# Four GLA output tiles ahead of the last key job in a hybrid encoder block with PEER experts

**Trace summary.** The page is one execution under the profiler, slowest core; times in us unless marked ns, Lnnn a source line. Parts: engine busy times, 40 slices in busy tenths (PEclk is TensorE's granted clock), DMA queues, the critical chain, the costliest instruction groups (busy, mean ns, idle before and its releaser), DMA issues.

```text
span 792.5 us, 6810 instructions; the slowest of 8 cores (784.4 to 792.5 us)
## 1 busy us (share of the span) xinstructions
PE 578.9 (73%) x2678; PEld 313.1 (40%) x2678; DVE 358.8 (45%) x577; ACT 141.9 (18%) x186; POOL 200.0 (25%) x171
## 2 busy tenths in 40 slices
PE   7799999999999999999820446554545545555665
PEld 7587666686787879445310111110101111111111
DVE  2784767353123451544799833334333343343100
ACT  3746474322033220103010100000000000000100
POOL 0110011000000000101548364444443444454200
PEclk9899999999999999999955775657575766565899
DMA  7994845988888349999999999999999999999995
GB/s 146 338 328 162 265 160 166 311 270 290 256 266 279 115 131 313 332 339 341 331 310 332 340 340 331 342 333 336 333 335 334 332 344 336 335 336 341 332 342 198
DMA packets 33298, 231.84 MB, mean 293 GB/s; under 512 B 3745, under 2 KB 3889, under 8 KB 5617
## 3 DMA queue, kind: packets, MB, share of 16 engines
q0 software_dynamic: 19152, 137.37, 51.4%
q1 hardware_dynamic: 13970, 93.86, 36.9%
q10 hardware_dynamic: 144, 0.17, 0.1%
HBM read 230.86 MB, written 0.52 MB: 292 GB/s over the span
## 4 chain that ended last, share of the span: by engine, by line
PE 44%; DMA 42%; DVE 5%; issue 4%; POOL 2%; ACT 2%; SPq 1%; DVEq 0%; POOLq 0%; ACTq 0%
DMA late<-peer_v,vbuf 35%; PE psum L765 7%; DMA ring_more<-peer_v,vbuf 6%; PE psum L787 3%; PE psum L703 3%; PE psum L1126 3%; PE psum L737 3%; PE psum L705 3%; PE psum L704 3%; PE psum L738 3%; PE psum L739 3%; PE psum L776 2%; DMA ring<-weights 2%; PE psum L720 1%; PE psum L721 1%
## 5 line engine op out<-in xcount | busy, mean ns | idle before, releaser
L1126 PE MATMUL psum<-late 128*64 128x512 f32 x232 | 90.5, 925 | 67.8 <-DMA late<-peer_v,vbuf 67.8
L1547 DVE SCALAR_TENSOR_TENSOR ring<-ring,late 128x2048 f32<-128x2048 f32 x37 | 84.5, 2293 | 114.8 <-DMA ring<-peer_u,vbuf 114.8
L1126 PE MATMUL psum<-ring_more,late 128*64 128x512 f32 x128 | 48.5, 902 | 77.8 <-DVE late L1555 47.1
L1126 PE MATMUL psum<-ring,late 128*64 128x512 f32 x152 | 55.1, 864 | 42.2 <-DMA ring<-peer_v,vbuf 42.2
L1147 DVE TENSOR_TENSOR w_parts<-ring,w_parts 128x2048 fp32r<-128x2048 f32 x23 | 53.0, 2305 | 55.6 <-ACT w_parts L477 55.5
L1126 PEld LDWEIGHTS psum<-late 128*64 128x64 f32 x232 | 19.6, 188 | 139.6 <-DMA late<-peer_v,vbuf 109.2
L465 POOL DMA_INDIRECT late<-peer_v,vbuf x29 | 53.6, 1847 | 71.8 <-PE psum L1126 67.9
L669 ACT ACTIVATE vbuf<-vbuf 128x16 f32<-128x16 f32 x4 | 0.9, 216 | 313.7 <-DVE ring_more L1547 313.7
L1547 DVE SCALAR_TENSOR_TENSOR ring_more<-ring_more,late 128x2048 f32<-128x2048 f32 x16 | 36.7, 2291 | 44.5 <-DMA ring_more<-peer_u,vbuf 44.5
L1126 PEld LDWEIGHTS psum<-ring_more,late 128*64 128x64 f32 x128 | 10.7, 188 | 115.9 <-DVE late L1555 53.4
L477 ACT CAST w_parts<-ring 128x2048 fp32r<-128x2048 f32 x24 | 45.6, 1900 | 35.8 <-PE psum L722 14.4
(11 more groups left out here) (243 smaller groups left out, 929.3 us busy)
## 6 DMA issues: line engine op xcount, KB each, us to landing
ring<-weights SPq DMA_DIRECT2D x64, 1024.0 KB, 10.4
late<-weights SPq DMA_DIRECT2D x10, 1024.0 KB, 21.2
ring_more<-weights SPq DMA_DIRECT2D x5, 1024.0 KB, 26.2
ring<-x_tok SPq DMA_DIRECT2D x4, 1024.0 KB, 11.7
ring<-x_t SPq DMA_DIRECT2D x3, 1024.0 KB, 20.2
ring<-x_t SPq DMA_DIRECT2D x4, 256.0 KB, 9.4
ring<-weights SPq DMA_DIRECT2D x4, 256.0 KB, 10.2
ring<-gate_w SPq DMA_DIRECT2D x1, 1024.0 KB, 22.7
```

The source lines that it names most:

```text
L1126: last = nc.tensor.matmul(psum[OWN * e:OWN * (e + 1), H_BANKS[i]], spread[:, b % 2, k], v_rows[:, BLOCK * c:BLOCK * (c + 1)], start=False, ...
L1547: nc.vector.scalar_tensor_tensor(out=row, in0=row, scalar=1.0, in1=n2, op0=ALU.mult, op1=ALU.mult, accum_out=dots[:, r:r + 1]).then_inc(s_ ...
```

**Timings so far.**

| | us |
|---|---|
| three runs, median (lowest to highest) | 796.73 (796.52 to 797.53) |
| profiled execution, its own time | 794.4 |
| its span on the slowest core, core 2 | 792.5 |
| spans of the eight cores | 784.4 to 792.5 |
| TensorE busy, core 2 | 578.9 (73%) |
| VectorE / ScalarE / GpSimd busy | 358.8 / 141.9 / 200.0 |
| moved by DMA | 231.84 MB, mean 293 GB/s |

**Reference program.**

```python
proj = einsum('bsd,de->bse', rms_norm(x), w_in)     # gq gk gv gr, gates, aq ak av
gla_out = rms_norm(gla(gq, gk, gv, gates)) * silu(gr)          # 4 heads, 1024 columns
att = rms_norm(dilated_attention(aq, ak, av))                   # 16 heads of 64, 1024 columns
h = x + einsum('bse,ed->bsd', concat(gla_out, att), w_out)      # 2048 x 2048
q = einsum('td,de->te', rms_norm(h), w_q)
# per token and PEER head: 16 of 16384 experts by two rounds of top 16
a = gelu(einsum('td,thkd->thk', n2(h), expert_u[eb]))
x_new = h + einsum('thk,thkd->td', gates * a, expert_v[eb])
out = rms_norm(x_new, final_norm_g)
```

**Change tried.** Four og tiles move from behind the last key job to the third and fourth key tile and behind them (og0 between ak1 and ak2, og1 behind ak2, og2 behind ak3, og3 ahead of ab). The four ab tiles stand together. The key tiles' banks and AB_BANKS change so that banks 0 to 3 are free for og and oa. Pair 3's steps b and c move from inside ab0 to behind oa2 and og3, and `values(3)` on VectorE ahead of the low part of the second ab tile. The waits follow.

```diff
--- before.py
+++ after.py
@@ -55,8 +55,8 @@
 
 ORDER = (["av0"] * 4 + ["gate", "gk"] + ["gq"] * 4 + ["gk", "gr0", "gr0"] * 2 + ["gk"] + ["gr1"] * 4 + ["aq0", "aq0", "av1"]
          + ["xt", "aq0"] * 2 + ["xt", "aq1", "aq1"] * 2 + ["av1", "gv0", "gv0"] * 2 + ["av1", "gv1", "gv1", "ak", "gv1", "gv1"]
-         + ["ak", "ak", "oa", "ak", "oa"] + ["ab", "oa", "ab", "ab", "ab"]
-         + ["oa", "og", "og", "og", "og", "oa", "og", "oa", "og", "oa", "og", "og", "oa"] + ["q"] * 16)
+         + ["ak", "og", "ak", "og", "oa", "ak", "og", "oa", "oa", "og"] + ["ab"] * 4
+         + ["oa", "og", "og", "og", "og", "oa", "oa", "oa", "oa"] + ["q"] * 16)
 NTILES = len(ORDER)
 
 
@@ -78,7 +78,7 @@
          + [("w", m) for m in range(XT, NTILES)])
 
 ALONE = len(M_AK)
-AB_BANKS = (6, 0, 1, 4)
+AB_BANKS = (6, 7, 5, 4)
 HEAD_BLOCKS = PEER_HEADS // 2
 K_ORDER = (0, 2, 1, 3)
 TURN_Q = (M_Q + LAST,) + tuple(min(M_Q + 4 * b + 4, NTILES - 1) for b in range(1, HEAD_BLOCKS))
@@ -128,7 +128,7 @@
     if m in M_GK:
         return HEAD_BANKS[M_GK.index(m)]
     if m in M_AK:
-        return (3, 1, 4, 1)[M_AK.index(m)]
+        return (3, 2, 4, 4)[M_AK.index(m)]
     return 4
 
 
@@ -711,12 +711,10 @@
                 for i in range(QUARTER):
                     between(m, i)
                     k = QUARTER * q + i
-                    for j in (3, 1, 2, 0):
+                    for j in (3, 0, 1, 2):
                         o, c = psum[:, AB_BANKS[j], 0:SEEN], slice(P * j, P * (j + 1))
-                        if k == 0 and j == 3:
-                            pe.wait_ge(s_ak_taken, ALONE)
-                        elif k == 0 and j == 0:
-                            pe.wait_ge(s_biased, ALONE)
+                        if k == 0:
+                            pe.wait_ge((s_biased, s_counted, s_y_att, s_ak_taken)[j], ALONE)
                         nc.tensor.matmul(o, hi[:, i, c], act_hi[:, k, 0:SEEN], start=(k == 0), stop=False)
                         nc.tensor.matmul(o, lo[:, i, c], act_hi[:, k, 0:SEEN], start=False, stop=False)
                         last = nc.tensor.matmul(o, hi[:, i, c], act_lo[:, k, 0:SEEN], start=False, stop=(k == KD - 1))
@@ -827,15 +825,14 @@
                 elif m == M_AK[2]:
                     pe.wait_ge(s_gla_y, 2)
                 elif m == M_AK[3]:
-                    pe.wait_ge(s_ak_taken, 2)
-                elif m == M_AB[0]:
-                    pe.wait_ge(s_v_rows, 2 * AT)
+                    pe.wait_ge(s_ak_taken, 3)
                 elif m == M_OG[0]:
+                    pe.wait_ge(s_gla_y, 1)
+                elif m == M_OG[4]:
                     pe.wait_ge(s_gla_y, 2)
-                    pe.wait_ge(s_ak_taken, ALONE + 3)
                 elif m in M_OA:
                     if m == M_OA[0]:
-                        pe.wait_ge(s_v_rows, 2 * AT)
+                        pe.wait_ge(s_ak_taken, 2)
                     pe.wait_ge(s_y_gained, M_OA.index(m) + 1)
                 elif M_Q <= m < M_Q + QUARTER:
                     pe.wait_ge(s_h_gain, m - M_Q + 1)
@@ -872,10 +869,6 @@
                     turn_heads(0)
                 elif m == M_AK[1] and k == 5:
                     turn_heads(1)
-                elif m == M_AB[0] and k == 1:
-                    pair_b(3)
-                elif m == M_AB[0] and k == 3:
-                    pair_c(3)
                 for a in range(ALONE - 1):
                     if m == M_AK[a + 1] and k == 2 and a:
                         pair_a(a)
@@ -892,28 +885,32 @@
                     scores(3)
                 elif m == M_GV[1][2]:
                     pair_a(0)
-                elif m == M_OA[1]:
+                elif m == M_OG[2]:
                     pair_a(3)
+                elif m == M_OA[2]:
+                    pair_b(3)
+                elif m == M_OG[3]:
+                    pair_c(3)
                 elif m == M_OA[3]:
                     pair_a(4)
-                elif m == M_OG[0]:
+                elif m == M_OG[4]:
                     pair_a(5)
-                elif m == M_OG[1]:
+                elif m == M_OG[5]:
                     pair_b(4)
                     pair_a(6)
-                elif m == M_OG[2]:
+                elif m == M_OG[6]:
                     pair_c(4)
                     pair_b(5)
                     pair_a(7)
-                elif m == M_OG[3]:
+                elif m == M_OG[7]:
                     pair_c(5)
                     pair_b(6)
-                elif m == M_OG[4]:
+                elif m == M_OA[4]:
                     pair_c(6)
                     pair_b(7)
-                elif m == M_OG[5]:
+                elif m == M_OA[5]:
                     pair_c(7)
-                elif m == M_OG[7]:
+                elif m == M_OA[6]:
                     pe.wait_ge(s_att_square, 1)
                     for e in range(2):
                         last = nc.tensor.matmul(psum[OWN * e:OWN * (e + 1), 5, P:P + 1], att_sq, ones[:, 0:1], start=True, stop=True)
@@ -1002,6 +999,8 @@
 
             def pair_b(a):
                 pe.wait_ge(s_probs, a + 1)
+                if a == ALONE:
+                    pe.wait_ge(s_ak_taken, ALONE + 2)
                 if a:
                     pe.wait_ge(s_counted, a)
                 for s in range(AT):
@@ -1011,6 +1010,8 @@
             def pair_c(a):
 
                 pe.wait_ge(s_counted, a + 1)
+                if a == ALONE:
+                    pe.wait_ge(s_ak_taken, ALONE + 3)
                 if a:
                     pe.wait_ge(s_y_att, a)
                 else:
@@ -1492,8 +1493,8 @@
             take_keys(3)
             bias(3)
             count_probs(3)
+            values(3)
             rest(M_AB[1])
-            values(3)
             rest(M_AB[2])
             rest(M_AB[3])
```

**Forecast.** TensorE bounds to about 295 us, then the transfer channel. Core 2: -4.6 + 1.3 + 0.5 = -2.8; core 7, then slowest: -4.3 + 1.8 = -2.5; span falls 2.7, so 796.7 - 2.7 = 794.0 us, range 792.0 to 797.6.

**Outcome.** The edit hardly moved the run time (-0.31%).

Over ten runs each the changed kernel has a median of 795.13 us and the one before 797.1; the ratio is 0.9969, with a 95% interval of 0.9959 to 0.9979. Two of the ten executions of the changed kernel fell into the chip's slower state (816 and 841 us); they are in the median and stay out of the ratio. Of 797 us the ratio makes 2.5 us less (1.7 to 3.3); 2.7 had been forecast.

What follows compares the result with a forecast made beforehand.

Steps and rivals of the forecast that it cites:

- Span = first gather + weights left + a constant: Whole span: first gather, transfer time of weights still unmoved, and about 415 us; three cores agreed within 1.2 us.
- the leftover: Weights still to move 4.4 us behind the first gather; would vanish: -4.6 us on core 2, -4.3 on core 7.
- The lead of 8.5 us: Weight loads from number 59 (60th tile) on flow without rest 8.5 us sooner; lead beyond the leftover is worth nothing.
- The chain behind the last key job: From oa4 to the turn of h before routing: 6.2 us won back of 7.5 lost to four moved tiles.
- my new waits: New waits of TensorE in pairs 6 and 7, behind the last key job, summing to 1.2 us.
- The whole delay: First gather 1.3 us later: 7.5 us lost ahead of the last key job's end less 6.2 won back.
- ab0's load: Issued 5.6 us before ScalarE wants it; stall of 0 to 6.5 us, taken as 0.5.
- the row that I set aside: Measured landings: a load alone took 5.1 us; of two issued together the second took 12.1.
- late ab0: Rival: ab0's load meets its followers, stall 6.4 us instead of 0.5, time 799.9 us; chance 0.12.
- clock falls: Rival: new waits ahead of routing lower TensorE's clock, costing 1.7 us, time 795.7 us; chance 0.06.
- a first gather 4 us later: Sign in the changed profile that would make the prediction wrong; 1 to 2 us later was expected on slow cores.

Runs made afterwards that it cites:

- e3: Kernel before the change, with the last two query tiles loaded to a sixteenth only: ratio 0.9929 to the kernel before.
- e7: Changed kernel with ab0's low part behind pair 3's bias and the last two query tiles loaded to a sixteenth: ratio 0.9964 to the kernel before.
- e1: Changed kernel with the low part of ab0 on VectorE moved behind pair 3's bias: ratio 0.9944 to the kernel before.
- e5: Changed kernel with 16 unread products on TensorE in ak3 ahead of pair 2's values: ratio 0.9985 to the kernel before.
- e6: Changed kernel with ab0's low part behind pair 3's bias and ab0's load held until oa0 is done: ratio 0.9941 to the kernel before.
- e2: The changed kernel measured again, unaltered: ratio 0.9973 to the kernel before.
- e4: Changed kernel with ab0's load held until oa0 is done: ratio 1.0003 to the kernel before.
- e8: Changed kernel with the second ab tile's load and all later ones held until the first has landed: ratio 0.9956 to the kernel before.

**Why the prediction came out as it did.**

**Span = first gather + weights left + a constant.** Right in the main. Eight cores of two kernels give a constant of 412.2 to 416.6, so it is a constant to 2 us or so and not to the 1.2 that three cores suggested; in the traces of the experiments, where the kernel before is 6 us quicker, it is 406.7 to 412.3. e3 shows the price of the leftover with the first gathers unmoved.

**The lead of 8.5 us.** Right on cores without a wait. Core 1's load of number 59 went out at 293.51 before and at 282.76 after; less 2.3 us by which it came to the change sooner, that is 8.5. The timeline of SP after:

```profile
282.76 0.33 SPq L416 DMA_DIRECT2D ring<-weights  x1
```

Where TensorE stalls it shrinks, to 3.6 us on core 2 (293.40 less 290.90, and 1.05 for its later arrival), but the gathers are late there too, and the leftover still goes. e7 shows that the surplus is worth nothing.

**The chain behind the last key job.** Right in its length: from oa4 to the turn of h I had 343.75 - 333.31 = 10.44 us, and core 1 shows 348.68 - 338.22 = 10.46. The new wait in it for GpSimd is 0.5 us; my new waits summed to 1.2, so the agreement to 0.02 is in part luck.

```profile
338.22 1.94 PE L785 MATMUL psum<-late,own_x 128*64 128x512 f32 x8
...
341.09 0.34 PE L1030 MATMUL psum<-work,ones 128*64 128x64 f32 x4 [0.49 <-POOL work L459]
...
348.68 2.05 PE L1042 MATMUL psum<-const,vbuf 128*128 128x128 f32 x16 [0.43 <-DVE vbuf L1527]
```

The whole delay was 0.8 us and not 1.3, so the miss lies in front. From the split of ak2 to oa4 it is 85.3 us before (333.31 - 247.98) and 92.4 after (338.22 - 245.79), 7.1 more and not 7.5. That is what the output tiles cost: seven of them ahead of the end of the last key job take 12.7 us from start to start, where three took 5.6, because one with another of its kind behind it takes 1.77 and not 1.87. In e1 the same distance is 0.7 us shorter again, and the whole delay 0.1: TensorE no longer waits 0.5 us for GpSimd's sum of pair 2, a wait that the kernel before has as well.

**ab0's load.** This is the term that was mis-sized. The place was right and so was the chain behind it, ScalarE, VectorE, TensorE. I took 0.5 us, nearest to a lone load, and measured 0 on the four cores that are ahead and 0.6 to 2.0 on the four that are behind. That a core could be either I did not see. Of the row that I set aside, two loads at once, I read only the second, 12.1 us. ab0's load is the first of its group, and the first of those two took 8.1; the 6.0 to 7.4 of the cores behind lie between that and the lone 5.1.

**The clock.** I had it as a rival, in another place (pairs 6 and 7) and at 1.7 us. It fell in ak3, behind the very stall that I had priced, and cost up to 3.0 us beyond the wait. The rivals "late ab0" and "clock falls" were one mechanism, with a joint price of up to 5. The Trainium skill (TensorE: Matmul & The Clock Gate, section HAM oscillation) says that waits for transfers throttle the engine and that keeping it fed avoids this. The traces agree in the main: 0.51 behind the wait of 2.00 us and 1.00 with e5's filler in its place. But the wait here is for VectorE, which is late because of a transfer, and core 0 kept 1.00 through a wait of 1.8 us.

So the forecast of 2.7 us less against the measured 2.5 is right in size for a mixed reason, and in part by luck. The leftover goes as forecast, and the delay of the chain is smaller by 0.5 us. The stall with its clock is larger, and it falls on one core of each pair. I had named a first gather 4 us later as a sign of being wrong, and core 2 shows 5.9 and core 6 shows 5.5, counted as the chain; on these two cores the prediction failed by its own sign. A core without the stall wins what is left over less 0.8; a stalled one with 4.6 us left over lies between 1.8 us less and 1.2 us more. The slowest core of a run is one or the other.

**What to carry to other kernels.**

When a transfer is moved closer to its use, look at what is queued behind the first consumer in an engine's program order: here 2.3 us of VectorE's work that nobody needed for another ten stood ahead of what TensorE wanted. Moving that one line took the changed kernel from 0.3% to 0.56% below the kernel before (e1); with e6 it is the fastest here of those that do the whole work. And once the channel is the limit from some point to the end, only the bytes still in it at that point count; a lead beyond them buys nothing.

**What was not expected of the hardware.**

A single wait of TensorE, with one of 0.5 us behind it, can bring the granted clock down to its lower level for some microseconds, and does so on some cores and not on others. The stretch from 284 to 291 us in the kernel after, core 0 (wait 1.8 us), then core 6 (wait 1.7 us):

```profile
284.00:291.00 7.00, 6.59 (x32) 2.89 (x34) 3.15 (x8) 1.02 (x2) 0.36 (x1) 1.00 0.18 32
...
284.00:291.00 7.00, 7.00 (x22) 3.06 (x20) 1.98 (x6) 0.00 (x0) 0.00 (x0) 0.55 0.00 0
```

The extra cost beyond the wait was 3.0 us on cores 2 and 6 and nothing on core 0; in e2 it was 1.5 and 1.2. In the kernel after, e2, e4 and e8 together, ten cores show the clock fallen there, each behind a wait of 1.2 to 3.6 us, and four more with waits of 1.1 to 1.8 us show neither the fall nor the extra cost. What decides between them is not shown.

And the same 1 MB load, issued on an idle queue, took 4.8 to 5.1 us to land on the cores of the kernel after that are ahead in their pair and 6.0 to 7.4 on those behind; with the followers held back the latter came to 4.9, 5.0, 5.3 and 6.6.
